# Eight conditioning sums moved out of the value stage, with a changed first stage, variance order and value turn

### What is the reference?

```python
for l in range(2):
    mod = silu(c) @ ada_w[l] + ada_b[l]              # 6 vectors of 1024: shift, scale, gate, twice
    h = rmsnorm(x, norm_g[l, 0]) * (1 + sc_m) + sh_m
    y = retention(h) if l == 0 else window_attention(h, k_band, v_band)
    x = x + (1 + gt_m) * rmsnorm(y, norm_g[l, 1])
    h = rmsnorm(x, norm_g[l, 2]) * (1 + sc_f) + sh_f
    x = x + (1 + gt_f) * rmsnorm(conv_ffn(h), norm_g[l, 3])
    # after layer 0: keys and values of a window of 128 for layer 1

# retention, 4 heads, q and k of 256, v and g of 512 columns each
o = masked_decayed(q @ k.T) @ v                      # per head
o = (o - mean(o)) * rsqrt(var(o) + eps)
y = (silu(g) * o) @ w_out
```

### Which lines change?

Six edits are made together.

1. Of the 14 units ahead of value weights, six stay; one more goes ahead of the third tokens piece, three ahead of later ones, and four ahead of weights of the gate projection.
2. In the first stage the window of `x` comes as a copy of its own (`xw`, contiguous); its mean square is made straight into columns and rooted from there; the additions to the eight shift units go from VectorE to ScalarE; GpSimd makes the low half of weight 1; hold products are added; the query table, the keys and the later constants are loaded later.
3. `center_square`, ScalarE's squares of a head, comes ahead of `gated_hi`, its copy of the gated output.
4. The variance of a head is made in four parts between the last products of tile 2, and its root is begun one tile earlier than its diagonal.
5. The turn of the values takes 14 transposes in place of 20 products, with whole 128-row tiles, and ScalarE alone copies them out.
6. In the attention, one hold product in each of six turns is left out, and GpSimd's scaling of the second head is made in two parts.

```diff
...
-UNITS_BEFORE = {N_Q: KT, N_Q + FIRST: KT, N_V: 4, N_XT + 2: 2}
+UNITS_BEFORE = {N_Q: KT, N_Q + FIRST: KT, N_V: 4, N_XT + 2: 3}
 for _h in range(1, RH):
     UNITS_BEFORE[N_K + 2 * _h + 1] = 3
     UNITS_BEFORE[N_K + 2 * _h + 2] = 3
 for _d in range(3, KT):
-    UNITS_BEFORE[N_XT + _d] = 4
+    UNITS_BEFORE[N_XT + _d] = 5 if _d < 6 else 4
 for _i in range(4):
     UNITS_BEFORE[N_G + _i + 2] = 1
-for _i in range(14):
-    UNITS_BEFORE[N_V + _i + 3] = 1
+    UNITS_BEFORE[N_G + 2 * _i + 7] = 1
+for _i in (3, 4, 6, 8, 10, 13):
+    UNITS_BEFORE[N_V + _i] = 1
 for _i in range(5):
...
-ON_POOL = set()
+ON_POOL = {N_Q + 1}
...
-            sp.dma_start(x_k[:, :, PRIOR:S], x_d[:, :, PRIOR:S]).then_inc(x_in[0], 16)
+            sp.dma_start(x_win, xw_d).then_inc(x_in[0], 16)
...
                 sp.dma_start(raw_places[place], pieces[i]).then_inc(raw_in[place], 16)
                 if i == 3:
-                    sp.dma_start(cols, cols_d).then_inc(tabs_in, 16)
-                if i == 5:
-                    sp.dma_start(pos, pos_d).then_inc(tabs_in, 16)
+                    sp.dma_start(cols[:, 0:C_CW], cols_d[:, 0:C_CW]).then_inc(tabs_in, 16)
+                if i == PLACE[N_Q + FIRST]:
+                    sp.wait_ge(xr_done, KT)
+                    sp.dma_start(qtab, qtab_d).then_inc(qtab_in, 16)
+                if i == PLACE[N_Q + FIRST] + 3:
+                    sp.dma_start(cols[:, C_CW:], cols_d[:, C_CW:]).then_inc(tabs_late, 16)
+                    sp.dma_start(pos, pos_d).then_inc(tabs_late, 16)
 
         @block.tensor
...
-            for k in range(KT):
-                last = pe.matmul(bank(6)[:, 0:W], mean_d, sq_w[:, k, :], start=(k == 0), stop=(k == KT - 1))
-            last.then_inc(st_used, 1)
-
-            pe.wait_ge(ms_row_out, 1)
+            mean_columns(sq_w, range(KT), bank(6)[:, 400:]).then_inc(ms_turned, 1)
+            root_spread(W, W // QB, bank(6), turned[:, 264:])
+            keep_clock(4, 7)
+            pe.wait_ge(own_row, 1)
             for j in range(2):
                 at = W - 2 * P + P * j
-                pe.matmul(bank(6)[:, 408 + j:409 + j], turned[0:1, at:at + P], ones[0:1, 0:1], start=True, stop=True)
-            root_columns(W, W // QB, bank(6)[:, 400:400 + W // QB], turned)
-            root_spread(W, W // QB, bank(6), turned[:, 264:])
+                last = pe.matmul(bank(5)[:, j:j + 1], turned[0:1, at:at + P], ones[0:1, 0:1], start=True, stop=True)
+            last.then_inc(st_used, 1)
+            keep_clock(2, 7)
 
             def key_squares(half):
 
@@ -731,11 +742,20 @@
                     last = pe.matmul(bank(6)[:, 0:W], mean_d, o_sb[:, h % 3, t, :], start=(t == 0), stop=(t == 3))
                 last.then_inc(mu_done, 1)
 
...
+            def variance_part(h, j):
+                if j == 0:
+                    pe.wait_ge(o_sqd, h + 1)
+                    if h > 0:
+                        pe.wait_ge(o_norm, h)
+                for i in range(4):
+                    last = pe.matmul(bank(7)[0:QB, COLUMNS + j:COLUMNS + j + 1], o_sq[:, i, QB * j:QB * j + QB],
+                                     mean_d[:, 0:1], start=(i == 0), stop=(i == 3))
+                if j == W // QB - 1:
+                    last.then_inc(ms_turned, 1)
+
             def head_variance(h):
...
+                for j in range(W // QB):
+                    variance_part(h, j)
...
+                        if h > 0 and t == 2 and k > 3:
+                            variance_part(h - 1, k - 4)
...
-                    if h > 0 and t == 2:
-                        head_variance(h - 1)
...
-                            at, to = K_AT[b], HD * (2 * b + t)
-                            low, high = slice(0, HD), slice(HD, P)
-                            pe.transpose(bank(4)[:, to:to + HD], VTt[low, t, at:at + P], ident[low, low])
-                            pe.transpose(bank(5)[:, to:to + HD], VTt[high, t, at + HD:at + KB], ident[high, high])
-                            pe.transpose(bank(4)[low, 256 + to:256 + to + HD], VTt[low, t, at + P:at + KB], ident[low, low])
-                            pe.matmul(bank(5)[high, 256 + to:256 + to + HD], VTt[high, t, at:at + HD], ident[high, high],
-                                      start=True, stop=True)
+                            at, to = K_AT[b], P * (2 * b + t)
+                            pe.transpose(bank(4)[:, to:to + P], VTt[:, t, at:at + P], ident)
+                            pe.transpose(bank(5)[0:HD, to:to + P], VTt[:, t, at + P:at + KB], ident)
+                            pe.transpose(bank(7)[:, to:to + P], VTt[:, t, at + HD:at + KB], ident)
                     for t in range(2):
-                        pe.transpose(bank(6)[0:HALO, P * t:P * t + P], VTt[:, t, HK_AT:K_AT[0]], ident)
-                        last = pe.transpose(bank(7)[:, HD * t:HD * t + HD], VTt[high, t, K_AT[0]:K_AT[0] + P], ident[high, high])
+                        last = pe.transpose(bank(6)[0:HALO, P * t:P * t + P], VTt[:, t, HK_AT:K_AT[0]], ident)
...
-                    hold_clock(3 if s in (HALO_AT, HALO_AT + 1) else 1, s % 2)
+                    hold_clock(3 if s in (HALO_AT, HALO_AT + 1) else 0, s % 2)
...
-                act.wait_ge(sh_set, k + 1)
+                u = KT + k
+                act.wait_ge(tabs_in, 16)
+                used(act, STREAM.index(("unit", u)))
+                act.activation(mods[:, u:u + 1], mods[:, u:u + 1], ACT.Identity,
+                               bias=cols[:, C_ADAB + u:C_ADAB + u + 1]).then_inc(sh_turned, 1)
+                act.wait_ge(sh_turned, k + 1)
                 act.wait_ge(xr_done, k + 1)
...
-                if k == 3:
-                    act.dma_start(qtab, qtab_d).then_inc(qtab_in, 16)
-                if k == 5:
-                    keys_in(0)
             feed(N_Q + FIRST)
+            keys_in(0)
             query_hi(0)
             keys_in(1)
             query_hi(1)
...
+                    if h > 0 and t == 1:
+                        center_square(h - 1)
                     if h > 1 and t == 1:
                         gated_hi(h - 2)
-                    if h > 0 and t == 1:
-                        center_square(h - 1)
                     if h < 2 and t > 1:
...
+                    act.activation(v_long.rearrange("p b t n c -> p (b t n c)"), bank(4), ACT.Copy).then_inc(v_tok, 1)
                     for n in range(2):
-                        act.activation(vtok[:, n, 0].rearrange("p b t c -> p (b t c)"), bank(4 + n)[:, 0:256],
-                                       ACT.Copy).then_inc(v_tok, 1)
-                    act.activation(v_first.rearrange("p t c -> p (t c)"), bank(7)[:, 0:P], ACT.Copy).then_inc(v_tok, 1)
+                        rows = slice(HD * n, HD * n + HD)
+                        last_keys = bank(5 + 2 * n)[rows].rearrange("p (b t n c) -> p b t n c", b=2, t=2, n=2)[:, :, :, n]
+                        act.activation(v_short[rows], last_keys, ACT.Copy).then_inc(v_tok, 1)
...
             units(5)
-            v.wait_ge(st_used, 1)
-            root_row(bank(6)[:, 0:W], W, turned)
+            v.wait_ge(ms_turned, 1)
+            first_ms = bank(6)[0:QB, 400:400 + W // QB]
+            v.tensor_scalar(ms_col[0:QB, 0:W // QB], first_ms, 1.0, EPS, ALU.mult, ALU.add).then_inc(ms_ready, 1)
+            v.tensor_scalar(x_mean[0:QB], first_ms, 1.0, EPS, ALU.mult, ALU.add)
             units(1)
-            root_diagonal(W, W // QB, bank(6)[:, 400:400 + W // QB], turned[:, 264:])
+            v.wait_ge(rs_ready, 1)
+            rooted[0] += 1
+            v.tensor_tensor(turned[0:QB, 264:264 + W].rearrange("p (j c) -> p j c", j=W // QB),
+                            ident[0:QB, 0:QB].unsqueeze(1).to_broadcast([QB, W // QB, QB]),
+                            ms_col[0:QB, 0:W // QB].unsqueeze(2).to_broadcast([QB, W // QB, QB]),
+                            ALU.mult).then_inc(rs_diag, 1)
             units(2)
-            v.wait_ge(tabs_in, 32)
+            v.wait_ge(tabs_in, 16)
...
-                    u = KT + k
                     units(1)
-                    used(v, STREAM.index(("unit", u)))
-                    v.tensor_tensor(mods[:, u:u + 1], mods[:, u:u + 1], cols[:, C_ADAB + u:C_ADAB + u + 1],
-                                    ALU.add).then_inc(sh_set, 1)
                 if k == 0:
                     feed(N_Q + FIRST - 1)
                 if k > 0:
                     window_lo(k - 1)
+                if k == 4:
+                    v.wait_ge(st_used, 1)
+                    v.tensor_copy(x_col[:, NH // P:], bank(5)[:, 0:2])
 
             def token_tmp(k):
...
-                    units(min(1, before_v - united[0]))
+                    units(min(2 if h == 1 and 2 < d < 6 else 1, before_v - united[0]))
...
+                    if h > 0 and t == 2:
+                        deviation(h - 1, end=False)
                     if h > 0 and t == 3:
-                        deviation(h - 1)
+                        deviation(h - 1, begin=False)
...
-            for n in range(2):
```

(86 more changed lines are left out.)

### What does the profiler show before the change?

One profiled execution on the slowest core, in us unless ns is written; L12 is line 12 of the kernel. 1 busy time (PEld: TensorE's weight loads), 2 busy tenths in 40 slices (PEclk: granted clock), 3 DMA queues, 4 the chain that ended last, 5 costly groups with the idle time before them and its releaser, 6 DMA issues.

```text
span 875.8 us, 15562 instructions; the slowest of 8 cores (866.2 to 875.8 us)
## 1 busy us (share of the span) xinstructions
PE 821.5 (94%) x6232; PEld 761.2 (87%) x6232; DVE 629.3 (72%) x1035; ACT 378.2 (43%) x685; POOL 119.0 (14%) x135
## 2 busy tenths in 40 slices
PE   4389999999999999999989999999999999999997
PEld 2287998888899999889987999999998878899975
DVE  2985875877957875788876999998886463534376
ACT  2355560312332222334464666566454554333464
POOL 0000000000000000000003455554000310122210
PEclk9699999999999999999999999999999999999999
DMA  8998873445146675988692699997975153589995
GB/s 263 346 307 229 242 231 95 137 125 185 77 170 219 239 220 181 293 265 246 193 312 80 205 273 275 268 273 241 320 251 176 65 155 112 178 271 291 289 315 180
DMA packets 58166, 192.46 MB, mean 220 GB/s; under 512 B 6172, under 2 KB 12653, under 8 KB 57838
## 3 DMA queue, kind: packets, MB, share of 16 engines
q1 hardware_dynamic: 49712, 177.67, 65.0%
q10 hardware_dynamic: 8382, 13.80, 5.5%
HBM read 187.72 MB, written 3.72 MB: 219 GB/s over the span
## 4 chain that ended last, share of the span: by engine, by line
PE 45%; DVE 30%; DMA 9%; issue 9%; ACT 4%; POOL 2%; SPq 1%; DVEq 0%; POOLq 0%; ACTq 0%
DVE w_split L1462 10%; PE ps L514 9%; PE ps L515 9%; PE ps L516 9%; PE ps L857 8%; DMA raw<-in_stream 8%; DVE raw L1445 5%; ACT w_split L1103 3%; DVE conv L1873 2%; PE ps L930 2%; PE ps L1014 2%; DMA raw_first<-in_stream 2%; DVE raw_first L1445 1%; PE ps L578 1%; DVE y_gated L1810 1%
## 5 line engine op out<-in xcount | busy, mean ns | idle before, releaser
L1462 DVE TENSOR_TENSOR w_split<-raw,w_split 128x1024 fp32r<-128x1024 f32 x162 | 205.6, 1274 | 56.1 <-ACT w_split L1103 55.0
L1103 ACT ACTIVATE w_split<-raw 128x1024 fp32r<-128x1024 f32 x162 | 170.5, 1056 | 147.0 <-DMA raw<-in_stream 110.2
L514 PE MATMUL ps<-tokens,w_split 128*128 128x260 f32 (+1 forms) x448 | 144.4, 322 | 13.9 <-DVE tokens L1520 11.7
L516 PE MATMUL ps<-tokens,w_split 128*128 128x260 f32 (+1 forms) x448 | 141.7, 316 | 0.0
L515 PE MATMUL ps<-tokens,w_split 128*128 128x260 f32 (+1 forms) x448 | 141.2, 315 | 0.0
L1445 DVE SCALAR_TENSOR_TENSOR raw<-raw,c_row 128x1024 f32<-128x1024 f32 x96 | 116.9, 1224 | 17.2 <-DMA raw<-in_stream 17.1
L514 PE MATMUL ps<-h_layer,w_split 128*128 128x260 f32 x368 | 105.3, 286 | 3.6 <-POOL h_layer L2032 2.5
L514 PEld LDWEIGHTS ps<-tokens,w_split 128*128 128x128 f32 x448 | 84.9, 190 | 23.1 <-issue 11.1
L516 PE MATMUL ps<-h_layer,w_split 128*128 128x260 f32 x368 | 104.0, 282 | 0.0
L515 PE MATMUL ps<-h_layer,w_split 128*128 128x260 f32 x368 | 103.9, 282 | 0.0
L1996 POOL TENSOR_TENSOR small<-small 65x4 f32<-65x4 f32 (+3 forms) x13 | 12.9, 994 | 575.3 <-DVE small L1484 326.6
(11 more groups left out here) (272 smaller groups left out, 1703.0 us busy)
## 6 DMA issues: line engine op xcount, KB each, us to landing
raw<-in_stream SPq DMA_DIRECT2D x312, 512.0 KB, 5.6
raw_first<-in_stream SPq DMA_DIRECT2D x16, 512.0 KB, 16.1
raw<-in_xt SPq DMA_DIRECT2D x8, 512.0 KB, 4.5
x_keys<-in_x ACTq DMA_DIRECT2D x2, 1528.0 KB, 17.0
gs_dram<-spare ACTq DMA_DIRECT2D x16, 130.0 KB, 5.4
silu_g<-gs_dram ACTq DMA_DIRECT2D x1, 2080.0 KB, 10.6
x_keys<-in_x SPq DMA_DIRECT2D x1, 1040.0 KB, 12.0
qtab<-in_qtab ACTq DMA_DIRECT2D x1, 1040.0 KB, 10.4
```

Of the source, the lines that this page charges most:

```text
L514: pe.matmul(o, wh, xh, start=first, stop=False)
L516: return pe.matmul(o, wl, xh, start=False, stop=last)
L1103: act.activation(split(m)[:, 0, :], landed(act, PLACE[m]), ACT.Copy).then_inc(w_hi, 1)
L1462: v.tensor_tensor(split(m)[:, 1, :], landed(v, PLACE[m]), split(m)[:, 0, :].bitcast(F32), ALU.subtract).then_inc(raw_used, 1)
```

### How long did it take before?

| what | value |
|---|---|
| median of 3 runs | 882.19 us (879.51 to 882.75) |
| the profiled execution's own time | 877.53 us |
| span of its slowest core (5) | 875.8 us; the cores lie from 866.2 to 875.8 us |
| busy: TensorE, VectorE, ScalarE, GpSimd | 94%, 72%, 43%, 14% |
| 0 to 37 us: TensorE busy, granted clock, DMA share | 11.45 us, 0.84, 0.91 |
| 37 to 66 us: the same | 25.05 us, 0.91, 0.99 (316 GB/s) |
| 66 to 86 us: the same | 19.77 us, 1.00, 0.85 |
| 340 to 427 us (value stage, start of the output projection) | 82.06 us, 1.00, 0.81 |

### What happened to the run time?

Run time went up by 1.2%.

The changed kernel took 893.47 us, the kernel before 882.34 us in the same comparison: a ratio of 1.0118 with a 95% interval of 1.0081 to 1.0154. It is slower by about 11 us, where 6 us less were forecast. In some executions of every kernel the cores of one die show a lower granted clock and run longer; the medians here count such executions, while the ratios and the stage means leave them, or those cores, out.

A forecast was written before the change was run, and what follows sets the result against it. TensorE was taken to bound the kernel where the change acts, except at the start, paced by VectorE. Terms of 3 (first stage), 2.5 (value stage) and 0.5 us (attention) sum to 6 us: 882.2 to 876.2 us, range 870.5 to 881.5 us.

The forecast's parts named there:

- fall where VectorE has slack: Sums moved from the value stage into earlier stages: claimed to fall in VectorE's slack, with no cost counted.
- The shorter chain: First stage: 3.6 us off the VectorE chain, less about 0.5 us for two added copies, counted as 3 us.
- Earlier squares and an earlier root: Value stage: waits of 1.7 and 1.9 us were mostly to go, counted as 2.5 us of the 3.6.
- mere safety: Value stage: eight conditioning sums of 1.22 us fewer, with their loads, make the gain safer; TensorE waited little for weights.
- ScalarE's exponentials keep the pace of the turns: Attention: about 1.3 us of exponentials per turn set the pace, so dropping six hold products gains only 0.5 us.
- The hold products left out: Attention: six hold products of 0.43 us go from the turns, counted as 0.5 us of 2.6.
- The value turn: Turn of the values: 14 turns in place of 20 issue in about the same time.
- a way to a slower kernel: Start: late GpSimd half and late keys lose 4 us each, giving 887 us; slower by over 0.5% had chance 0.08.

### Why was the prediction wrong?

**The main cause: sums moved to where they were called free.** The prediction looked at how busy VectorE was in the stages that took over eight sums, found slack, and priced the move at nothing: the sums "fall where VectorE has slack". This is the step that failed. Four of them went to the tokens stage, and it grew from 102.1 to 123.5 us (mean of the cores), more than the kernel's whole loss of 11 us. The cause is the order in which the sums are taken against the order of the stream. With only the steps changed at which VectorE takes them, the same stream and the same 74 us of VectorE work, the stage took 107.2 us, which is 16 of the 21 us back, and the kernel 883.09 us; VectorE's wait for tokens fell from 32.5 to 2.7 us. With this part of the change alone put into the kernel before, that kernel took 901.08 us. With the four sums put back ahead of value weights, the stage took 102.1 us and the kernel 882.38 us. That is level with the kernel before, and so is the kernel with the order put right: mending this stage takes away the loss and does not bring the 6 us.

**The mechanism.** Pieces are fetched in stream order into few places, so the queue cannot ask for a piece of tokens before VectorE has freed places by taking the sums ahead of it. In the changed kernel two or three sums were untaken when VectorE wanted pieces 3 to 6; the queue asked for them only then, and the whole landing (4.6 to 6.5 us on core 6) lay open, over rounds with 8.5 us of work where TensorE's round is about 11.7 us. Rounds with four sums, as many as before, took 15.5 and 17.3 us, so the fifth sum is not needed for the loss. With one sum left late, the queue asked 1.5 to 3.3 us earlier than VectorE wanted the piece; TensorE's round hid most of the rest, and the stage lost 5.0 us on the mean of the cores. With all four in time it lost 5.1 us. Of these 5.1 us VectorE's longer wait for the pieces of the sums is a likely part (core 6: 14.6 us against 10.8 us in the changed kernel, two of the waits 3 to 4 us long at the stage's start); no run took it away by itself.

**The clock adds to it.** The granted clock of the tokens stage was 1.00 before, 0.93 after and 0.98 with the order put right (core 6): behind three of its five waits for low halves TensorE ran for some us at its lower level, 1.2 GHz instead of 2.4. On core 6 the stage grew by 25.8 us, of which TensorE stood idle for 18.1 us; the other 7.7 us go with its slower products. The Trainium skill describes this pattern on the page "TensorE: Matmul & The Clock Gate", section "HAM oscillation — how this bites in real kernels": a wait for data lets the clock fall back, and the next tile starts slow. The trace agrees, with 109.93 us of busy TensorE for the work of 102 us.

**First stage: the gain came, and the next stretch took it back.** The shorter chain, without the copied row, the low half and the additions on VectorE, was to give 3 us. The first product came 4.8 us earlier and the end of the key squares 2.8 us earlier, near the forecast, and no wait of TensorE names GpSimd's half of the second weight. But the gate and key projections behind it took 4.4 us more, which had no term. With the four sums ahead of gate weights put back ahead of value weights they took 155.8 instead of 159.2 us: 3.4 us of it was again a move priced at nothing, and TensorE's wait for low halves in this stretch fell from 2.3 us to under 0.3 us (mean of the cores). For the whole kernel that move paid all the same: with these four sums back the value stage took 64.7 instead of 59.5 us, and the kernel 897.83 us.

**Value stage: right sign, too small, partly for another reason.** Earlier squares and an earlier root were to take away the waits for the squares and for the diagonal and give 2.5 us, and the eight sums fewer counted as mere safety. The stage fell by 5.5 us. With the old order put back and the sums still gone it took 61.5 us: the order is worth 2.0 us, near its term, and the fewer sums the larger 3.5 us. But the wait for the squares went with the sums and not with the order. On the mean of the cores it was 1.7 us before; with six sums TensorE had none, even in the old order, and with ten sums in the new order it still waited 1.6 us. With ten sums the stage took 64.7 us in the new order and 64.8 us in the old, so the order's 2.0 us shows with six sums only; the two profiles differ in the granted clock of the stage (0.99 with the new order, 0.96 with the old, mean of the cores) and hardly in TensorE's idle time (0.2 and 0.4 us).

**Turn and attention: undersized.** The step that said ScalarE's exponentials keep the pace of the turns failed. The hold products left out gave 1.6 us (from the first transpose of probabilities to the last product of probabilities and values, 18.2 us before, 16.6 us after), where 0.5 us was counted, and TensorE found its data ready: from the value turn to the first product of the attention's output it never stood idle, before or after. The value turn, whose 14 transposes were taken to need the time of the 20 products, gave 1.3 us: 2.86 us before and 1.53 us after, 0.11 us for each whole tile.

**The sum.** Gains of 2.8, 5.5 and 3.1 us are 11.4 us on the mean of the cores, nearly twice the forecast 6 us; losses of 4.4 and 21.4 us outweigh them. The prediction also named a way to a slower kernel: a late half from GpSimd and late keys at the start, 4 us lost by each. TensorE never waited for GpSimd's half, and for the key squares it waited 0.9 us on the mean of the cores; the loss came by another way.

### What carries over to other kernels?

When work with its own loads is moved along an in-order stream, count for each later piece how many pieces stand ahead of it and how many the consumer has taken when it wants it. Spare busy time says nothing of this. Equal counts took away most of the loss here, though not all: 5.1 us stayed. If one side of the schedule is edited, edit the other in the same rounds. And price a late piece against the slack of the round: wait plus work against the bounding engine's round.

### What was not expected of the hardware?

- The slowest of eight cores can give back half of what the mean wins. With the four sums put back ahead of value weights the cores took 872.7 us on the mean of nine executions, against 875.9 us in twenty of the kernel before, but the slowest of them 880.2 against 881.7 us. In its profile the value stage took 61.4 us on core 5 and 71.8 us on core 2, and the granted clock there (window, its length, busy engines, clock, DMA share, GB/s) was 0.97 on core 5 and 0.88 on core 2:

```profile
338.00:400.00 62.00, 61.38 (x517) 60.04 (x516) 50.23 (x70) 23.23 (x23) 4.77 (x3) 0.97 0.78 249
```

```profile
342.00:415.00 73.00, 68.41 (x522) 66.86 (x522) 50.74 (x70) 23.31 (x23) 5.92 (x3) 0.88 0.71 216
```

- VectorE's idle time at a load need not cost as much as it lasts, and the cost is not in proportion. On core 6, 26.3 us of waits for tokens cost the stage 8.4 us, and 32.5 us of them, with three more sums to take, cost it 25.8 us.
